# Differential attention of an encoder layer: scores and attend as plain float32 matmuls on unsplit operands, by halves of the keys

## The edit

Keys, queries, values and transposed probabilities are kept as one float32 copy; their high and low parts are no longer made. A scores step covers one half (512) of the keys and both maps: two float32 matmuls that contract 64 partitions each, map 0 on partitions 0 to 63 and map 1 on 64 to 127, into two PSUM banks. VectorE's bias step takes the two maps' halves in two instructions; after the second half the maxima of the halves are joined, and both exponentials wait for that. Attend is eight float32 matmuls of 128 columns in place of sixteen of 256. VectorE writes the scaled keys straight to SBUF, and ScalarE the values, queries and transposed probabilities. The splits of weights stay where they stood.

```diff
-        VS = at("values_hi_lo", [P, 2 * ST, 2 * P], 64 * KB, F32R)
-        KS = at("keys_hi_lo", [P, 2, S], 80 * KB, F32R)
+        VS = at("values", [P, 2 * ST, P], 64 * KB)
+        KS = at("keys", [P, S], 80 * KB)
...
-            def scores(h, m):
-                fill(("scores", h, m))
-                if m == 0:
-                    for half in range(2):
-                        wait_taken("k", h, half)
+            def scores(h, half):
+                fill(("scores", h, half))
+                wait_taken("k", h, half)
+                if half == 0:
                     wait_taken("q heads", h // 4)
-                for c in range(0, S, HALF):
-                    mm(SC[:, c:c + HALF], QD[:, h, m, :], KS[:, m, c:c + HALF], start=True, stop=False)
-                    ins = mm(SC[:, c:c + HALF], QL[:, h, m, :], KS[:, m, c:c + HALF], start=False, stop=True)
+                r = slice(half * HALF, (half + 1) * HALF)
+                for m in range(2):
+                    d = slice(m * DH, (m + 1) * DH)
+                    ins = mm(PS[4 + m], QT[d, h, :], KS[d, r], start=True, stop=True)
...
-                    v = VS[:, 2 * i + h % 2, :]
-                    mm(acc[:, 0:2 * P], ATH[:, i, :], v, start=(i == 0), stop=False)
-                    ins = mm(acc[:, 0:2 * P], ATL[:, i, :], v, start=False, stop=(i == ST - 1))
+                    ins = mm(acc[:, 0:P], AT[:, i, :], VS[:, 2 * i + h % 2, :], start=(i == 0), stop=(i == ST - 1))
...
-            def k_high(h, half):
-                act.wait_ge(k_scaled, 2 * h + half + 1)
-                r = slice(half * HALF, (half + 1) * HALF)
-                A(KS[0:DH, 0, r], PS[half][0:DH, :], ACT.Copy)
-                signal_high(A(KS[DH:P, 1, r], PS[half][DH:P, :], ACT.Copy), "k", h, half)
...
             def exp(h, m):
-                act.wait_ge(*in_sbuf("scores", h, m))
+                act.wait_ge(neg_max_ready, h + 1)
...
             def q_high(i):
-                A(QD[0:DH, hs, 0, :], bank[0:DH], ACT.Copy)
-                A(QD[DH:P, hs, 0, :], bank[0:DH], ACT.Copy)
-                A(QD[0:DH, hs, 1, :], bank[DH:P], ACT.Copy)
-                signal_high(A(QD[DH:P, hs, 1, :], bank[DH:P], ACT.Copy), "q heads", i)
+                signal_free(A(QT[:, 4 * i:4 * i + 4, :], tiles(PS[BANK["q heads", i][0]]), ACT.Copy), "q heads", i)
...
-                V.tensor_tensor(PS[half], PS[half], XRSTD[:, half * HALF:(half + 1) * HALF],
-                                ALU.mult).then_inc(k_scaled, 1)
+                if h == 0:
+                    dve.wait_ge(x_summed, 2 * (KT - 1))
+                r = slice(half * HALF, (half + 1) * HALF)
+                signal_free(V.tensor_tensor(KS[:, r], PS[half], XRSTD[:, r], ALU.mult), "k", h, half)
...
-            def k_low(h, half, ahead=None):
-
+            def k_splits(h, half, ahead=None):
                 split_for("k", h, half, 1, ahead=ahead)
-                dve.wait_ge(*high_taken("k", h, half))
-                r = slice(half * HALF, (half + 1) * HALF)
-                V.tensor_tensor(KS[DH:P, 0, r], PS[half][0:DH, :], KS[0:DH, 0, r].bitcast(F32), ALU.subtract)
-                signal_free(V.tensor_tensor(KS[0:DH, 1, r], PS[half][DH:P, :], KS[DH:P, 1, r].bitcast(F32),
-                                            ALU.subtract), "k", h, half)
...
-            def bias_scores(h, m):
+            def bias_scores(h, half):
...
-                signal_free(V.tensor_tensor_reduce(out=PM[:, m, :], in0=SC[:, :], in1=BT[:], scale=-(DH ** -0.5),
-                                                   scalar=3e38, op0=ALU.add, op1=ALU.min,
-                                                   accum_out=NM[:, h % 2, m:m + 1]), "scores", h, m)
-                split_for("scores", h, m)
+                r = slice(half * HALF, (half + 1) * HALF)
+                for m in range(2):
+                    ins = V.tensor_tensor_reduce(out=PM[:, m, r], in0=PS[4 + m], in1=BT[:, r], scale=-(DH ** -0.5),
+                                                 scalar=3e38, op0=ALU.add, op1=ALU.min, accum_out=NMH[:, half, m:m + 1])
+                signal_free(ins, "scores", h, half)
+                if half:
+                    dve.wait_ge(*in_sbuf("scores", h, 1))
+                    V.tensor_tensor(NM[:, h % 2, :], NMH[:, 0, :], NMH[:, 1, :], ALU.min).then_inc(neg_max_ready, 1)
+                split_for("scores", h, half)
...
-            def probs_low(h):
+            def probs_splits(h):
                 for i in range(2):
-                    ks = slice(4 * i, 4 * i + 4)
-                    columns_low(ATH[:, ks, :], ATL[:, ks, :], "probs", h, i)
+                    split_for("probs", h, i)
```

More of the change, by code:

```diff
@@ L194, in k_part @@
         if part == 0:
-            _place(("k", h, half), half, high=True)
+            _place(("k", h, half), half)
         _step("k", h, half, part, units=[FIRST[("k", h)]])
     def v_job(pair, j):
-        _place(("v", pair, j), 2 + j % 2 if pair == 0 else j % 2, high=True)
+        _place(("v", pair, j), 2 + j % 2 if pair == 0 else j % 2)
         _step("v", pair, j, units=[FIRST[("v", pair)], FIRST[("v", pair)] + 1])
@@ L241, in _schedule @@
     linear("q", 1, hi=1)
-    _transposes("q heads", 0, bank=6)
+    _transposes("q heads", 0, bank=6, high=False)
     linear("q", 1, lo=1)
@@ L259, in _schedule @@
         for i in range(2):
-            _transposes("probs", h, i)
+            _transposes("probs", h, i, high=False)
         if last:
@@ L271, in _schedule @@
             if h == 1:
-                _transposes("q heads", 1, bank=7)
+                _transposes("q heads", 1, bank=7, high=False)
             if h % 2:
@@ L419, in build @@
         XTL = at("x_t_lo", [P, 2, KT, HALF], 32 * KB, F32R)
-        VS = at("values_hi_lo", [P, 2 * ST, 2 * P], 64 * KB, F32R)
-        KS = at("keys_hi_lo", [P, 2, S], 80 * KB, F32R)
+        VS = at("values", [P, 2 * ST, P], 64 * KB)
+        KS = at("keys", [P, S], 80 * KB)
         PM = at("scores", [P, 2, S], 88 * KB)
-        ATH = at("probs_t_hi", [P, ST, P], 96 * KB, F32R)
-        ATL = at("probs_t_lo", [P, ST, P], 100 * KB, F32R)
+        AT = at("probs_t", [P, ST, P], 96 * KB)
         BT = at("bias_tile", [P, S], 104 * KB)
         MASK = at("mask", [P, S], 108 * KB)
-        QD = at("q_hi_twice", [P, HEADS, 2, P], 112 * KB, F32R)
-        QL = at("q_lo_twice", [P, HEADS, 2, P], 120 * KB, F32R)
+        QT = at("q_t", [P, HEADS, P], 112 * KB)
         XT = [at(f"x_t_{i}", [P, KT, HALF], (64, 88)[i] * KB) for i in range(2)]
@@ L514, in build @@
         NM = keep("neg_max", [P, 2, 2])
+        NMH = keep("neg_max_halves", [P, 2, 2])
         LS = keep("exp_sums", [P, HEADS, 2])
@@ L526, in build @@
         FIX = ROWS[:, 4 * DH:].rearrange("p (g c) -> p g c", c=HALO)
-        OSQ = keep("head_squared", [P, P])
+        OSQ = at("head_squared", [P, P], 117 * KB)
         for start, count in ((offset_of["own_t"], 1), (offset_of["own_t_hi"], 2), (offset_of["attn_out"], 1),
@@ L570, in build @@
         x_diagonals = sem("x_diagonals")
-        k_scaled = sem("k_scaled")
         columns_loaded = sem("columns_loaded")
@@ L579, in build @@
         bias_ready = sem("bias_ready")
+        neg_max_ready = sem("neg_max_ready")
         gate_bias_loaded = sem("gate_bias_loaded")
@@ L755, in _ @@
                 load_units(loaded, split_before_bias(h))
-            sp.wait_ge(k_scaled, 2 * HEADS)
+            for half in range(2):
+                sp.wait_ge(*in_sbuf("k", HEADS - 1, half))
             sp.dma_start(H[:], t["x_own"][0:P, :]).then_inc(residual_loaded, 16)
@@ L1278, in take, with signal_free, v_out @@
                 A(dst, PS[BANK[job][0]], ACT.Copy, scale=scale).then_inc(bank_free[BANK[job][0]], 1)
-            def k_high(h, half):
-                act.wait_ge(k_scaled, 2 * h + half + 1)
-                r = slice(half * HALF, (half + 1) * HALF)
-                A(KS[0:DH, 0, r], PS[half][0:DH, :], ACT.Copy)
-                signal_high(A(KS[DH:P, 1, r], PS[half][DH:P, :], ACT.Copy), "k", h, half)
-            def v_high(pair, lo=0, hi=4):
+            def signal_free(ins, *what):
+                ins.then_inc(bank_free[BANK[what][0]], 1)
+            def v_out(pair, lo=0, hi=4):
                 for j in range(lo, hi):
@@ L1291, in v_high @@
                         n = 2 * j + i
-                        ins = A(VS[:, 2 * n:2 * n + 2, 0:P], tiles(PS[BANK["v", pair, j][0]])[:, 2 * i:2 * i + 2, :],
+                        ins = A(VS[:, 2 * n:2 * n + 2, :], tiles(PS[BANK["v", pair, j][0]])[:, 2 * i:2 * i + 2, :],
                                 ACT.Copy, scale=RS[:, C_X + n:C_X + n + 1])
-                    signal_high(ins, "v", pair, j)
+                    signal_free(ins, "v", pair, j)
             def exp(h, m):
-                act.wait_ge(*in_sbuf("scores", h, m))
+                act.wait_ge(neg_max_ready, h + 1)
                 A(PM[:, m, :], PM[:, m, :], ACT.Exp, scale=-1.0, bias=NM[:, h % 2, m:m + 1],
@@ L1303, in columns_high, with probs_out @@
```

(101 more changed lines are left out.)

## The computation

```python
def diff_attention(q, k, v, rel_bias, lam, lambda_init, subln_g):
    # q,k: (B,S,H=8,2,Dh=64); v: (B,S,H,128); 128-query blocks, S = 1024
    for blk in range(S // Q_BLOCK):
        ...
        s = einsum('bqhmd,bkhmd->bhmqk', q[:, q0:kl], k[:, :kl]) * scale
        s = s + bias[None, :, None]                    # T5 bias, block-causal mask
        s = where(allowed, s, NEG_INF)
        p = softmax(s, axis=-1)                        # two maps m of each head
        a = p[:, :, 0] - lam * p[:, :, 1]
        outs.append(einsum('bhqk,bkhe->bqhe', a, v[:, :kl]))
    o = rmsnorm(concatenate(outs, axis=1), subln_g) * (1.0 - lambda_init)
    ...
# Around it: a combined input projection, a pooling branch, gates, cross-attention and an MLP.
```

## The kernel as it stood

| what | value |
|---|---|
| median of 3 runs | 560.76 us (557.78 to 562.71) |
| profiled execution, its own time | 560.48 us |
| its span (slowest core) | 558.3 us; all cores 540.6 to 558.3 |
| busy share of the span | PE 90%, PEld 77%, DVE 71%, ACT 52%, POOL 20% |
| TensorE busy from 131 to 286 us (five stretches) | 31.72 + 28.40 + 32.26 + 27.83 + 33.00 = 153.2 of 155 us |
| splits of keys by VectorE, one instruction | 684 and 694 ns, 16 of each |
| splits of values by VectorE | 32 instructions, 14.0 us busy |

### Profiler output for the unedited kernel

The page is one execution under the profiler, slowest core; times in us unless marked ns, Lnnn a source line. Parts: engine busy times, 40 slices in busy tenths (PEclk is TensorE's granted clock), DMA queues, the critical chain, the costliest instruction groups (busy, mean ns, idle before and its releaser), DMA issues.

```text
span 558.3 us, 7331 instructions; the slowest of 8 cores (540.6 to 558.3 us)
## 1 busy us (share of the span) xinstructions
PE 504.1 (90%) x2802; PEld 429.6 (77%) x2802; DVE 395.5 (71%) x494; ACT 288.4 (52%) x437; POOL 112.9 (20%) x77
## 2 busy tenths in 40 slices
PE   0989958999999999999997679999999898999995
PEld 0678945889988898889986679788888776887774
DVE  0879899777177814774277676999877488987785
ACT  1863624333133212331233689857786578987673
POOL 0599665152032401431121000000000000000000
PEclk9979989999999999999998798999999999999998
DMA  7945174672051601370079988997995599999981
GB/s 180 287 117 204 61 235 140 228 223 96 1 147 31 201 0 32 121 206 22 2 137 329 278 261 215 334 327 195 302 350 212 150 336 297 302 312 309 306 319 42
DMA packets 65666, 109.50 MB, mean 196 GB/s; under 512 B 3368, under 2 KB 25128, under 8 KB 65120
## 3 DMA queue, kind: packets, MB, share of 16 engines
q1 hardware_dynamic: 65488, 108.96, 63.8%
q10 hardware_dynamic: 144, 0.09, 0.1%
HBM read 105.32 MB, written 3.71 MB: 195 GB/s over the span
## 4 chain that ended last, share of the span: by engine, by line
PE 49%; DVE 20%; DMA 12%; ACT 8%; issue 7%; POOL 3%; SPq 0%; DVEq 0%; ACTq 0%; POOLq 0%
PE bank L857 14%; PE bank L859 14%; PE bank L858 14%; DVE w_lo L1557 10%; DMA w_raw<-in_w_ff 5%; ACT w_hi L1233 2%; DMA w_raw<-in_w_cq 2%; DMA x_t<-in_x_keys_t 2%; PE transpose_banks L882 2%; DMA w_raw<-in_w_ckv 2%; POOL x_rstd L813 1%; POOL w_hi L780 1%; ACT x_t_hi L1257 1%; DVE keys_hi_lo L1669 1%; DVE bank L1621 1%
## 5 line engine op out<-in xcount | busy, mean ns | idle before, releaser
L1557 DVE TENSOR_TENSOR w_lo<-w_raw,w_hi 128x1024 fp32r<-128x1024 f32 x170 | 211.9, 1284 | 36.1 <-POOL w_hi L780 18.4
L1233 ACT ACTIVATE w_hi<-w_raw 128x1024 fp32r<-128x1024 f32 x128 | 129.9, 1054 | 35.3 <-DMA w_raw<-in_w_ff 12.7
L780 POOL TENSOR_SCALAR w_hi<-w_raw 128x1024 fp32r<-128x1024 f32 x42 | 54.2, 1297 | 120.3 <-PE bank L859 78.1
L857 PE MATMUL bank<-w_hi,x_t_hi 128*128 128x256 f32 x256 | 74.6, 291 | 2.0 <-DVE w_lo L1557 2.0
L858 PE MATMUL bank<-w_lo,x_t_hi 128*128 128x256 f32 x256 | 73.5, 287 | 0.0
L859 PE MATMUL bank<-w_hi,x_t_lo 128*128 128x256 f32 x256 | 73.4, 287 | 0.0
L857 PEld LDWEIGHTS bank<-w_hi,x_t_hi 128*128 128x128 f32 x256 | 50.2, 196 | 3.2 <-DVE w_lo L1557 2.8
L857 PE MATMUL bank<-x_t_hi,w_hi 128*128 128x512 f32 x128 | 52.0, 406 | 0.4 <-DVE w_lo L1557 0.3
L859 PE MATMUL bank<-x_t_hi,w_lo 128*128 128x512 f32 x128 | 50.7, 396 | 0.0
L857 PE MATMUL bank<-w_hi,act_t_hi 128*128 128x512 f32 (+1 forms) x120 | 47.6, 397 | 3.4 <-DVE act_t_lo L1871 1.9
L858 PE MATMUL bank<-x_t_lo,w_hi 128*128 128x512 f32 x128 | 50.6, 395 | 0.0
(11 more groups left out here) (220 smaller groups left out, 1090.5 us busy)
## 6 DMA issues: line engine op xcount, KB each, us to landing
w_raw<-in_w_ff SPq DMA_DIRECT2D x64, 512.0 KB, 13.9
w_raw<-in_w_in SPq DMA_DIRECT2D x32, 512.0 KB, 7.8
w_raw<-in_w_gate SPq DMA_DIRECT2D x16, 512.0 KB, 7.3
w_raw<-in_w_ckv SPq DMA_DIRECT2D x16, 512.0 KB, 14.5
x_t<-in_x_keys_t SPq DMA_DIRECT2D x8, 512.0 KB, 12.0
bias_tile<-row_scratch SPq DMA_DIRECT2D x8, 512.0 KB, 5.4
w_raw<-in_w_b_proj SPq DMA_DIRECT2D x8, 512.0 KB, 7.7
w_raw<-in_w_a_proj SPq DMA_DIRECT2D x8, 512.0 KB, 11.8
```

What stands on the lines that cost most here:

```text
L780: nc.gpsimd.tensor_scalar(WH[slot][:], WR[RAW[u][0]][:], 1.0, 1.0, ALU.mult, ALU.mult).then_inc(w_hi, 1)
L857: mm(acc, ah, bh, start=start, stop=False)
L1233: A(WH[slot][:], WR[RAW[high][0]][:], ACT.Copy).then_inc(w_hi_act, 1)
L1557: V.tensor_tensor(WL[slot][:], WR[RAW[split][0]][:], WH[slot][:].bitcast(F32), ALU.subtract).then_inc(w_lo, 1)
```

## On the chip

The edit cost 0.86% of the run time.

The changed kernel takes 566.14 us against 560.82 us of the kernel before in the same comparison, medians of 20 runs each; the ratio is 1.0086 with a 95% interval of 1.0065 to 1.0106. By the ratio that is 4.8 us slower, inside the 1% band and clear of no change; the ratio leaves out the few executions in which cores of one die ran at a lower clock (the longest took 605.21 us), which the medians include. The profiled execution took 562.93 us, with a span of 561.1 us on its slowest core.

A forecast was written before the change was run, and what follows sets the result against it. TensorE's matmul stream was taken to bound the kernel between 131 and 286 us. Scores +6, attend -2, softmax chain +4, gain ahead of the attention -4 and shorter waits -3 sum to +1 us: 562 us, range 552 to 572.

The forecast's parts named there:

- The size of the scores step: Scores matmuls on TensorE: 1.3 us per step against 0.91, about 0.8 us more per head, 6 in all.
- The forecast's way to a faster kernel: Scores steps: the two maps' matmuls overlap fully and the chain still hides, near 553 us; chance of faster 0.28.
- Attend: Attend on TensorE: 16 products at half of 0.227 us become 8 at about 0.2, 2 us less in all.
- The softmax chain: Softmax chain in the heads: about 6 us against 5.45 of covering matmuls, 0.5 us more per head, 4 in all.
- The gain ahead of the attention: Between 70 and 101 us: the removed query, key and value lows give about 4 us.
- The waits within the heads and at the last head: Within the heads and at the last head: shorter waits give 3 us.

## Afterwards

### Why the prediction of no change was right, and which of its terms were off

The prediction, 562 us with a range of 552 to 572 and no change beyond 1% as its likeliest outcome, held: 566.1 us, ratio 1.0086, 4.8 us slower where the sum gave 1. Its mechanism was right in the main: where the attention runs, TensorE sets the pace, so that 50 us less work for VectorE and 23 us less for ScalarE bring little, and what TensorE pays more for the scores costs.

**The main cause.** In the changed kernel a scores step, with the gaps at its sides, takes 0.36 us more of TensorE (4.01 us instead of 3.65 from the first step of a head to its second, with 12 products between), 16 times, 5.8 us in all. Timelines of TensorE, the first product of the two steps of a head, before and then after:

```profile
214.43 0.40 PE L919 MATMUL score_banks<-keys_hi_lo,q_hi_twice 128*128 128x512 f32 x1
...
218.09 0.39 PE L919 MATMUL score_banks<-keys_hi_lo,q_hi_twice 128*128 128x512 f32 x1
...
234.12 1.13 PE L920 MATMUL score_banks<-keys,q_t 64*128 64x512 f32 x4
...
238.13 1.13 PE L920 MATMUL score_banks<-keys,q_t 64*128 64x512 f32 x4
```

With keys and queries rounded so that each product is one instruction, a step needed 0.62 us less, two heads 2.5 us less, and the whole kernel was 7.5 us faster than the change; with the two maps one after the other a step needed 0.86 us more and the kernel, whose softmax chain was short again, was 8.7 us slower. The time follows the price of the step in both directions, though not all of 16 steps' worth arrives. Attend alone in plain float32 made the kernel before 3.3 us faster, so the rest of the change, scores and softmax chain together, costs about 8.1 us.

**The size of the scores step was forecast well, from a wrong picture, so by luck.** The forecast took three quarters of the time that a step's two float32 products need one after the other, 1.3 us in place of 0.91, 0.4 us more per step, on the guess that only the second instruction of one map meets the first of the other. Timelines of the changed kernel, cut to instants within one step, show another thing:

```profile
234.11 0.19 PEld L920 LDWEIGHTS score_banks<-keys,q_t 64*128 64x128 f32 x2 [0.35 <-issue]
234.12 0.70 PE L920 MATMUL score_banks<-keys,q_t 64*128 64x512 f32 x2
...
234.65 0.60 PE L920 MATMUL score_banks<-keys,q_t 64*128 64x512 f32 x2
```

Two loads or two matmuls are merged in each line: both maps start at once, and the second instructions of both start 0.53 us later. The overlap is complete. A plain float32 product of 512 columns took 0.86 us in the kernel before, two instructions of 0.43; but the step takes 1.05 us to the next product, 0.19 more, and 0.2 us more go into the distances at its sides (0.32 us ahead of it and 0.34 behind the next product, instead of 0.23). Where the two maps ran one after the other, on one half of the array at a time, the same four instructions show what this extra is. Timelines of TensorE, cut to instants:

```profile
238.85 0.69 PE L920 MATMUL score_banks<-keys,q_t 64*128 64x512 f32 x1
...
239.38 0.59 PE L920 MATMUL score_banks<-keys,q_t 64*128 64x512 f32 x1
...
239.81 0.59 PE L920 MATMUL score_banks<-keys,q_t 64*128 64x512 f32 x1
...
240.24 0.59 PE L920 MATMUL score_banks<-keys,q_t 64*128 64x512 f32 x1
```

The inner instructions stand 0.43 us apart, the price of before; only the first (0.53) and the last (0.52, to the next product at 240.76 us) take 0.1 us more. So going into the step and out of it costs 0.19 us inside and 0.2 at the sides, 0.39 in all, and the two rounds cost 0.86. The forecast's way to a faster kernel, full overlap at 0.86 us, did happen as overlap, 0.05 us under the 0.91 of the four split products, and the 0.39 us of entering and leaving, which the forecast had at nothing, turned it into 0.34 us more, nearly all of the 0.36. With one instruction per product the step kept the same distances at its sides.

The weight load of the step starts with its matmul, after 0.35 us without a load, while the loads elsewhere run one product ahead. The Trainium skill, on the page "TensorEngine Tiling (Array Packing)", under Key Properties, says that changing the tiling mode drains the engine. The gaps here agree with it: 0.09 us ahead of the step and 0.11 behind it beyond the usual distance. Not all of the gap behind need be the mode's: behind attend, which uses the whole array, the next products also stand 0.31 us apart, 0.08 more than usual.

**Attend.** The forecast was 2 us less in all. On TensorE a head's attend went from 1.92 us to 1.70, with 0.08 more behind it, so 0.14 us a head or 1.1 in all; the measured 3.3 us of attend alone holds more than that, and 2.2 us of it stand between the first and the last head. The forecast took 0.2 us for a product of attend as the price of a float32 transposition; its row shows eight of these in 0.79 us, 0.1 each. A product of attend, issued as two instructions, took 0.21 us (1.70 for eight), so the value was right by luck.

**The softmax chain** was forecast at 0.5 us a head. In steady heads it is 0.33 us of waiting: the transposes start 0.56 us after the product ahead of them, where it was 0.23 before (242.91 to 243.14 us). The chain takes 5.8 us from the first bias step of the second half to the end of the combining, and the matmuls that cover it about 5.5. A row of TensorE before, and then timelines of all engines of the changed kernel in one head:

```profile
242.91 0.40 PE L859 MATMUL bank<-x_t_hi,w_lo 128*128 128x512 f32 x1
...
239.31 0.69 DVE L1668 CUSTOM_DVE_ANT_0 scores<-score_banks,bias_tile 128x512 f32<-128x512 f32 x1 [1.57 <-PE score_banks L920]
...
240.85 1.15 ACT L1293 ACTIVATE scores<-scores,neg_max 128x1024 f32<-128x1024 f32 x1 [8.54 <-DVE neg_max L1673]
...
242.00 1.14 ACT L1293 ACTIVATE scores<-scores,neg_max 128x1024 f32<-128x1024 f32 x1
...
243.78 1.29 DVE L1681 SCALAR_TENSOR_TENSOR scores<-scores,map_factor 128x1024 f32<-128x1024 f32 x1
...
244.56 0.39 PE L859 MATMUL bank<-x_t_hi,w_lo 128*128 128x512 f32 x1
245.12 1.09 PE L882 MATMUL transpose_banks<-columns,scores 128*128 128x128 f32 x8 [0.17 <-DVE scores L1681]
```

Both exponentials stand in the chain now. At head 1 the chain costs more, 2.48 us on the slowest core and 1.6 on the average of the cores (0.2 before), as its bias step stands behind a weight that has not landed. Timelines of GpSimd, VectorE and TensorE there:

```profile
112.58 1.05 POOL L780 TENSOR_SCALAR w_hi<-w_raw 128x1024 fp32r<-128x1024 f32 x1 [8.08 <-DMA w_raw<-in_w_gate]
...
113.66 1.23 DVE L1546 TENSOR_TENSOR w_lo<-w_raw,w_hi 128x1024 fp32r<-128x1024 f32 x1 [3.03 <-POOL w_hi L780]
114.81 0.68 DVE L1668 CUSTOM_DVE_ANT_0 scores<-score_banks,bias_tile 128x512 f32<-128x512 f32 x1
...
121.46 1.09 PE L882 MATMUL transpose_banks<-columns,scores 128*128 128x128 f32 x8 [2.48 <-DVE scores L1681]
```

The same late weight held VectorE before too (2.21 us ahead of its low part, 3.03 after); then the exponential of the first map had been done by that time. With 12 more matmuls put ahead of the transposes in heads 2 to 6 the two-head period fell by 0.8 us, 2.0 us in all five heads, and the measured time by 5 us, so the chain is a cause of its own; 2 us of its share are shown by the stages, and the rest that the time suggests is not. On the average of the cores this order is still about 2 us slower than the kernel before (553.9 against 551.7 us, timed beside each other), so the chain in these heads is not the whole loss.

**The gain ahead of the attention failed.** The forecast took 4 us there, because VectorE was busy 30.2 of the 31 us from 70 to 101 us. The first scores matmul came only 1.1 us earlier on the average of the cores. The same stretch of the changed kernel (length; busy us and instructions of PE, PEld, DVE, ACT and POOL; granted clock, DMA share, GB/s):

```profile
70.00:101.00 31.00, 25.60 (x106) 18.58 (x105) 25.94 (x36) 9.09 (x18) 16.60 (x12) 0.89 0.68 199
```

VectorE is now busy 25.9 us. What remains in its place is waiting for the high parts of weights from GpSimd, which itself waits for these weights to land: timelines of VectorE and GpSimd.

```profile
86.90 1.23 DVE L1546 TENSOR_TENSOR w_lo<-w_raw,w_hi 128x1024 fp32r<-128x1024 f32 x1 [0.95 <-POOL w_hi L780]
...
79.21 1.38 POOL L780 TENSOR_SCALAR w_hi<-w_raw 128x1024 fp32r<-128x1024 f32 x1 [0.73 <-DMA w_raw<-in_w_in]
```

A full engine was taken for the limit, though the weights right behind it were as late. In the kernel before, TensorE had waited for the removed work in this stretch only ahead of the first scores, for the low parts of the queries, 1.0 to 1.2 us on every core. That wait is gone, and it is the 1.1 us that the stretch gained. On the slowest core most of even this was lost again. Rows of TensorE and of the stretch from 82 to 86 us, before and then after:

```profile
82.00:86.00 4.00, 4.00 (x18) 3.23 (x17) 3.97 (x5) 2.27 (x4) 3.86 (x3) 0.85 0.92 237
89.18 0.47 PE L919 MATMUL score_banks<-keys_hi_lo,q_hi_twice 128*128 128x512 f32 x1 [1.14 <-DVE q_lo_twice L1778]
...
79.83 0.77 PE L857 MATMUL bank<-w_hi,own_t_hi 128*128 128x512 f32 x1 [3.91 <-DVE w_lo L1546]
82.00:86.00 4.00, 4.00 (x13) 3.12 (x13) 3.95 (x2) 0.60 (x1) 3.32 (x3) 0.50 0.88 228
```

After a wait for the low part of a weight (3.99 us before, 3.91 after) the granted clock was at the lower of its two levels, 1.2 GHz, in both, and products of 512 columns stood 0.43 us apart instead of 0.23. Before the change it was back at the upper level from about 83 us (0.85 in this stretch), and after it from about 86 (0.50). Six products more at the lower level cost about 1.2 us, an estimate from these distances, and the first scores started at 88.84 us, against 89.18. Over the whole kernel VectorE's wait for GpSimd's high parts grew from 18.4 to 25.2 us.

**The waits within the heads and at the last head** were forecast at 3 us less. The one of 0.42 us that TensorE had in heads 3 and 5 for the low part of a weight is gone (4.07 to 4.01 us from step to step in spite of the dearer step), and in the heads that compute values the removed splits paid for part of the dearer steps: their periods went from 42.34 and 41.97 to 42.33 us on the average of the cores, where the others of the steady heads went from 18.3 to 19.3. At the last head nothing was gained: from its second step to its transposes it went from 10.9 to 11.9 us, and from its first step to its second from 7.0 to 6.5.

**The balance**, by the averages of the cores: steps +5.8, attend -1.1, the chain about +3.4 (0.33 us in six heads and 1.4 more in head 1), the stretch ahead of the attention -1.1, the stretch behind it +0.9, which the forecast did not have, and about -3 that is left for the shorter waits. Together that is the +4.9 of the averages. Most of the 4 us between this and the forecast of +1 is the gain ahead of the attention, which was 1.1 us and not 4.

### What to carry to other kernels

Where a matmul engine sets the pace, compare the two forms by the time from the product ahead of them to the product behind them: two products on the two halves of the array overlapped completely here and still lost to four split products, by the 0.39 us that entering and leaving cost. Before work taken off a full engine is booked as gain, look at what waits for it and at what would have released it next; here TensorE waited 1.1 us for the removed work, and the next to be late was the arrival of weights. And a step that now needs both halves of a row lengthens the chain behind it: count how many matmuls cover that chain in the steady heads and in the first ones, where loads are late, separately.

### What the runs showed of the hardware

- Products that contract partitions 0 to 63 and 64 to 127 started in the same 0.01 us, also as pairs of plain float32 instructions: 1.05 us for four, against 1.91 us when all four used one half. The Trainium skill says of such packing, on the page "TensorE: Matmul & The Clock Gate", Part 3, that matmuls in distinct row groups run concurrently, starting a few ns apart. The trace agrees at its resolution of 0.01 us.
- A visit of the 64-partition form between full-array products cost about 0.39 us beside its own rounds: 0.19 inside the step and 0.2 at its sides, the latter the same whether the step had two instructions or four (0.32 and 0.34 us instead of 0.23 in both). One instruction per product took 0.43 us for the pair, 0.2 more than the 0.23 of one full-array product of the same type and length.
